# RWKV sample tile: masks of four samples per 32 partitions, state products on parts of the array, another order of the steps around tile 3

**Profiler page.** The page is one execution under the profiler, slowest core; times in us unless marked ns, Lnnn a source line. Parts: engine busy times, 40 slices in busy tenths (PEclk is TensorE's granted clock), DMA queues, the critical chain, the costliest instruction groups (busy, mean ns, idle before and its releaser), DMA issues.

```text
span 2876.8 us, 39746 instructions
## 1 busy us (share of the span) xinstructions
PE 2492.2 (87%) x15770; PEld 2105.4 (73%) x15770; DVE 1675.0 (58%) x1989; ACT 1126.1 (39%) x1370; POOL 361.8 (13%) x160
## 2 busy tenths in 40 slices
PE   5996798688779999969977986888499999999993
PEld 5995685434779999969965854348488888888883
DVE  6853765424433122158537654333589898989895
ACT  4441000353222112134420003632477777777773
POOL 2330000000133433323300000002100000000001
PEclk9996898696889999989978977968699999999997
DMA  4210311300122343122203113101699999999993
GB/s 148 78 61 15 126 52 51 117 27 23 37 91 91 104 148 110 60 94 83 63 16 126 52 51 109 34 16 52 265 420 400 384 380 386 379 387 378 386 371 119
DMA packets 115994, 452.27 MB, mean 157 GB/s; under 512 B 12834, under 2 KB 47522, under 8 KB 86370
## 3 DMA queue, kind: packets, MB, share of 16 engines
q1 hardware_dynamic: 110882, 431.92, 40.9%
q0 software_dynamic: 2624, 9.44, 1.0%
q10 hardware_dynamic: 2304, 8.39, 0.7%
HBM read 415.00 MB, written 42.95 MB: 159 GB/s over the span
## 4 chain that ended last, share of the span: by engine, by line
PE 78%; DVE 11%; ACT 4%; issue 2%; DMA 2%; POOL 1%; another core or an unknown queue 1%; DVEq 0%; SPq 0%; ACTq 0%; POOLq 0%; PEldq 0%
PE ps_buf L507 30%; PE ps_buf L2324 11%; PE ps_buf L2328 6%; PE ps_buf L2355 6%; PE ps_buf L2361 3%; PE ps_buf L1160 3%; PE ps_buf L1196 2%; ACT arena L1725 2%; PE ps_buf L1641 2%; PE ps_buf L1675 1%; PE ps_buf L1148 1%; PE ps_buf L1828 1%; DVE h_buf L571 1%; PE ps_buf L2339 1%; DVE xl_buf L575 1%
## 5 line engine op out<-in xcount | busy, mean ns | idle before, releaser
L507 PE MATMUL ps_buf<-xh_buf,whl_buf 128*128 128x288 f32 x3648 | 661.4, 302 | 77.9 <-POOLq L165 39.8
L2446 DVE TENSOR_TENSOR ring_lo<-ring,high_buf 128x2048 fp32r<-128x2048 f32 (+2 forms) x288 | 594.7, 2111 | 52.2 <-ACT high_buf L2402 50.0
L507 PEld LDWEIGHTS ps_buf<-xh_buf,whl_buf 128*128 128x128 f32 x3648 | 547.6, 191 | 91.0 <-issue 65.2
L2402 ACT CAST high_buf<-ring 128x2048 fp32r<-128x2048 f32 (+2 forms) x288 | 503.0, 1764 | 128.5 <-PE ps_buf L2328 68.9
L507 PE MATMUL ps_buf<-xl_buf,whl_buf 128*128 128x288 f32 x1824 | 396.9, 299 | 0.0
L495 POOL TENSOR_TENSOR whl_buf<-arena,whl_buf 128x1024 fp32r<-128x1024 f32 (+1 forms) x114 | 295.4, 2591 | 598.5 <-ACTq L165 597.8
L492 ACT CAST whl_buf<-arena 128x1024 fp32r<-128x1024 f32 (+1 forms) x114 | 124.7, 1094 | 493.2 <-PE ps_buf L507 474.9
L507 PEld LDWEIGHTS ps_buf<-xl_buf,whl_buf 128*128 128x128 f32 x1824 | 297.8, 192 | 0.0
L2324 PE MATMUL ps_buf<-high_buf,xbh_buf 128*128 128x512 f32 (+1 forms) x768 | 289.8, 377 | 5.3 <-ACT high_buf L2402 5.3
L2324 PE MATMUL ps_buf<-high_buf,xbl_buf 128*128 128x512 f32 (+1 forms) x768 | 288.4, 375 | 0.0
L2328 PE MATMUL ps_buf<-ring_lo,xbh_buf 128*128 128x512 f32 (+1 forms) x768 | 196.1, 377 | 0.0
(11 more groups left out here) (520 smaller groups left out, 3442.7 us busy)
## 6 DMA issues: line engine op xcount, KB each, us to landing
ring<-d_moe_up SPq DMA_DIRECT2D x128, 1024.0 KB, 7.7
ring<-d_moe_dn SPq DMA_DIRECT2D x80, 1024.0 KB, 7.3
ring<-d_moe_up SPq DMA_DIRECT2D x64, 768.0 KB, 6.7
arena<-d_w_in SPq DMA_DIRECT2D x54, 512.0 KB, 3.6
arena<-d_w SPq DMA_DIRECT2D x44, 512.0 KB, 3.6
arena<-d_w SPq DMA_DIRECT2D x16, 704.0 KB, 4.1
arena<-d_pages_c SPq DMA_DIRECT2D x64, 128.0 KB, 2.0
cols_buf<-d_w_out SPq DMA_DIRECT2D x16, 512.0 KB, 3.6
```

The costliest lines, as they stand in the source:

```text
L507: last = nc.tensor.matmul(ps_buf[0:rows, b + a_, 0:HALF], w, m[:, a_ * HALF:(a_ + 1) * HALF], start=start, stop=stop)
L2402: ac.copy(high_part(n), ring[:, 2048 * slot:2048 * slot + unit_cols(n % BLOCK_UNITS)])\
L2446: ve.tensor_tensor(low_part(n), ring[:, at:at + unit_cols(n % BLOCK_UNITS)], high_part(n).bitcast(F32), ALU.subtract).then_inc(S("moe_lo"), 1)
```

**Starting point.**

- median of 3 runs: 2880.74 us (2874.5 to 2887.06)
- the profiled execution's own time: 2879.0 us
- its span in the profile: 2876.8 us
- mean granted TensorE clock: 0.902
- TensorE matmul / weight load busy: 2492.2 us (87%) / 2105.4 us (73%)
- VectorE / ScalarE busy: 1675.0 us (58%) / 1126.1 us (39%)
- chain that ended last: PE 78%, DVE 11%, ACT 4%

**Computes.**

```python
def rwkv7_scan(r, w, k, v, kk, a, S0):
    def step(S, inp):
        rt, wt, kt, vt, kkt, at = inp
        sa = jnp.einsum('bhvk,bhk->bhv', S, kkt)
        S = S * wt[:, :, None, :] - sa[..., None] * (at * kkt)[:, :, None, :] + vt[..., None] * kt[:, :, None, :]
        return S, jnp.einsum('bhvk,bhk->bhv', S, rt)
    xs = tuple(jnp.moveaxis(t.astype(jnp.float32), 1, 0) for t in (r, w, k, v, kk, a))
    S, ys = lax.scan(step, S0.astype(jnp.float32), xs)
    return jnp.moveaxis(ys, 0, 1), S
...
    # the sparse part compresses keys and values of the cached pages: "hidden" in the kernel
    hid = jax.nn.silu(jnp.einsum('bcjgf,jfe->bcjge', blocks, cmp_w1))
```

**Change tried.**

1. `kmask` and `rmask` keep, for both pairs of heads at once, only the 32 token columns of the half that a sample lies in (2 x 8 x 32 instead of 8 x 64). The X and Y matmuls of a sample write 32 PSUM partitions, at partition 0 or 32, instead of 64.
2. `umask` and `vmask` hold four sample columns of 128 per pair of heads, with `seg4` as the mask. The state's add is 16 matmuls with 32 rows of weights, 64 output partitions and 256 columns, one head each, instead of 8 with 64 rows, 128 partitions and 512 columns. VectorE adds only the two diagonal blocks of each pair into the states.
3. The masks are made earlier in VectorE's order, without waits for their use. Tile 4's X moves ahead of tile 3's Y on TensorE, and tile 4 uses PSUM bank 3 in place of 6 for X and U.
4. `hidden_pe(1, 0)` follows Y of tile 4 directly, the state's add comes behind it, then `hidden_pe(1, 1)`, and only then the head norm's transposes. VectorE takes each hidden sum in the matching order.

```diff
-        rmask = sp3.take(NB, 64)
+        rmask = sp3.take(2, NB, 32)
...
-        kmask = cols_buf[:, 2048:2560].rearrange("p (b t) -> p b t", b=NB)
-        umask = cols_buf[:, 0:1024].rearrange("p (b c) -> p b c", b=NB)
-        vmask = cols_buf[:, 1024:2048].rearrange("p (b c) -> p b c", b=NB)
+        kmask = cols_buf[:, 2048:2560].rearrange("p (j b t) -> p j b t", j=2, b=NB)
+        umask = cols_buf[:, 0:1024].rearrange("p (j b c) -> p j b c", j=2, b=4)
+        vmask = cols_buf[:, 1024:2048].rearrange("p (j b c) -> p j b c", j=2, b=4)
...
             rw_u_pe(3)
+            rw_x_pe(4)
             rw_y_pe(3)
-            rw_x_pe(4)
             rw_u_pe(4)
             rw_y_pe(4)
-            rw_add_pe()
...
         def hidden_values_pe():
             pe = nc.tensor
-            pe.wait_ge(S("rw_tile"), len(TILES))
...
             hidden_pe(1, 0).then_inc(S("rw_hid"), 1)
+            rw_add_pe()
+            pe.wait_ge(S("rw_tile"), len(TILES))
+            pe.wait_ge(S("rw_state"), len(TILES))
+            hidden_pe(1, 1).then_inc(S("rw_hid"), 1)
             hn_pe(1)
-            hidden_pe(1, 1).then_inc(S("rw_hid"), 1)
             hn_pe(0)
...
+        def samples_pe(out, mask, j):
+            for b4 in range(4):
+                for r_ in range(2):
+                    b = 4 * r_ + b4
+                    nc.tensor.matmul(out[32 * r_:32 * r_ + 32, P * j:P * j + P], mask[:, j, b, :], S0s[:, j, b, :],
+                                     start=b4 == 0, stop=False)
...
         def rw_add_pe():
             pe = nc.tensor
-            n = TILES[4][1]
-            for j in range(2):
-                pe.wait_ge(S("rw_umask"), j + 1)
-                for g in range(2):
-                    o = ps_buf[:, 2 * j + g, 0:512]
-                    pe.matmul(o, TK[0:n, 4, P * j:P * j + P], umask[0:n, 4 * g:4 * g + 4, :], start=True, stop=False)
-                    last = pe.matmul(o, TK[0:n, 4, 256 + P * j:256 + P * j + P], vmask[0:n, 4 * g:4 * g + 4, :],
-                                     start=False, stop=True)
-                last.then_inc(S("rw_add"), 1)
+            for at, rows, sig in ((256, vmask, "rw_vmask"), (0, umask, "rw_umask")):
+                pe.wait_ge(S(sig), 1)
+                for j in range(2):
+                    for f in range(2):
+                        c = P * j + 64 * f
+                        for r_ in range(2):
+                            t = slice(32 * r_, 32 * r_ + 32)
+                            last = pe.matmul(ps_buf[64 * f:64 * f + 64, 2 * j + r_, 0:256], TK[t, 4, at + c:at + c + 64],
+                                             rows[t, j, :, 64 * f:64 * f + 64], start=at > 0, stop=at == 0)
+            last.then_inc(S("rw_add"), 1)
...
             rw_x_dve(v, 2)
+            rw_spread_dve(v, rmask, 1, "rw_rmask")
             rw_second_dve(v, 4, 0)
             rw_u_dve(v, 2)
             rw_levels_dve(v, (4,), (12,), {1: (rw_state_dve, 2), 2: (rw_x_dve, 3)})
+            rw_spread_dve(v, kmask, 0, "rw_kmask")
             rw_u_dve(v, 3)
+            rw_x_dve(v, 4)
             rw_state_dve(v, 3)
+            rw_tokens_dve(v, vmask, TK[0:64, 4, 512:768], "rw_vmask")
+            rw_u_dve(v, 4)
+            rw_tokens_dve(v, umask, XU[0:64, 1, :], "rw_umask")
             rw_samples_dve(v)
...
+        def rw_spread_dve(v, dst, which, sig):
+            same = tb("segbt").rearrange("p (b t) -> p b t", b=NB)[:, 0:4, 0:32].unsqueeze(1).to_broadcast([P, 2, 4, 32])
+            for j in range(2):
+                src = kr(j, 4, which, 64).rearrange("p (r t) -> p r t", r=2).unsqueeze(2).to_broadcast([P, 2, 4, 32])
+                v(nc.vector.tensor_tensor(dst[:, j].rearrange("p (r b) t -> p r b t", r=2), src, same, ALU.mult),
+                  *([S(sig)] if j else []))
+
+        def rw_tokens_dve(v, dst, src, sig):
+            nc.vector.wait_ge(S("rw_y"), 3)
+            for j in range(2):
+                v(nc.vector.tensor_tensor(dst[0:64, j], src[:, P * j:P * j + P].unsqueeze(1).to_broadcast([64, 4, P]),
+                                          seg4[0:64].unsqueeze(2).to_broadcast([64, 4, P]), ALU.mult), *([S(sig)] if j else []))
...
-            ve.wait_ge(S("rw_add"), 2)
+            ve.wait_ge(S("rw_add"), 1)
             for j in range(2):
-                for g in range(2):
-                    w = S0s[:, j, 4 * g:4 * g + 4, :]
-                    v(ve.tensor_tensor(w, w, ps_buf[:, 2 * j + g, 0:512].rearrange("p (b c) -> p b c", b=4), ALU.add))
+                for f in range(2):
+                    r_ = slice(64 * f, 64 * f + 64)
+                    w = S0s[r_, j, :, r_].rearrange("p (r b) c -> p r b c", r=2)
+                    v(ve.tensor_tensor(w, w, ps_buf[r_, 2 * j:2 * j + 2, 0:256].rearrange("p r (b c) -> p r b c", b=4), ALU.add))
...
                     rw_dve(v)
+                    eng.wait_ge(S("rw_hid"), 1)
+                    hidden_sum_dve(v, 2)
                     hn_dve(v, 1)
-                    for u in (2, 3):
-                        eng.wait_ge(S("rw_hid"), u - 1)
-                        hidden_sum_dve(v, u)
+                    eng.wait_ge(S("rw_hid"), 2)
+                    hidden_sum_dve(v, 3)
                     hn_dve(v, 0)
```

More of the change, by code:

```diff
@@ L320, in build @@
         ups = sm.take(2, 4)
+        seg4 = sm.take(4)
         sums = sm.take(2, 3, 8)
@@ L1231, in rw_ckb_act, with solve_bank @@
             ac.sem_inc(S("rw_ckb"), 1)
+        def samples_pe(out, mask, j):
[4 more added lines that the diff above has]
+                                     start=b4 == 0, stop=False)
+        def solve_bank(i):
+            return 6 if i < 4 else 3
         def rw_x_pe(i):
@@ L1235, in rw_x_pe @@
             t0, n = TILES[i]
+            bx = solve_bank(i)
             pe.wait_ge(S("rw_inv"), i + 1)
-            pe.wait_ge(S("rw_state"), i + 1)
-            if i == 4:
+            if i < 4:
+                pe.wait_ge(S("rw_state"), i + 1)
+            else:
                 pe.wait_ge(S("rw_state_in"), 16)
+                pe.wait_ge(S("rw_kmask"), 1)
             for j in range(2):
-                o = ps_buf[0:n, 6, P * j:P * j + P]
+                o = ps_buf[0:n, bx, P * j:P * j + P]
                 if i < 4:
@@ L1244, in rw_x_pe @@
                 else:
[L1245 to L1248, removed]
+                    samples_pe(ps_buf[:, bx, :], kmask, j)
                 for f in range(2):
                     c = P * j + 64 * f
-                    last = pe.matmul(ps_buf[0:n, 6, c:c + 64], M2[i][0:n, 2 * f + j, 0:n], TK[0:n, i, 512 + c:512 + c + 64],
+                    last = pe.matmul(ps_buf[0:n, bx, c:c + 64], M2[i][0:n, 2 * f + j, 0:n], TK[0:n, i, 512 + c:512 + c + 64],
                                      start=False, stop=f == 1)
@@ L1260, in rw_u_pe @@
                 q = (h % 2) * 2 + h // 2
-                last = pe.matmul(ps_buf[0:n, 6, 256 + 64 * h:256 + 64 * h + 64], Dt[i][0:n, q * n:q * n + n],
+                last = pe.matmul(ps_buf[0:n, solve_bank(i), 256 + 64 * h:256 + 64 * h + 64], Dt[i][0:n, q * n:q * n + n],
                                  XU[0:n, 0, 64 * h:64 * h + 64], start=True, stop=True)
@@ L1274, in rw_y_pe @@
                 else:
[L1275 to L1278, removed]
+                    pe.wait_ge(S("rw_rmask"), 1)
+                    samples_pe(ps_buf[:, 7, :], rmask, j)
                 if j == 0:
@@ L1405, in rw_x_dve @@
             nc.vector.wait_ge(S("rw_X"), i + 1)
-            v(nc.vector.tensor_copy(XU[0:n, 0, :], ps_buf[0:n, 6, 0:256]), S("rw_X_out"))
+            v(nc.vector.tensor_copy(XU[0:n, 0, :], ps_buf[0:n, solve_bank(i), 0:256]), S("rw_X_out"))
         def rw_u_dve(v, i):
@@ L1410, in rw_u_dve @@
             nc.vector.wait_ge(S("rw_U"), i + 1)
-            v(nc.vector.tensor_copy(XU[0:n, 1, :], ps_buf[0:n, 6, 256:512]), S("rw_U_out"))
+            v(nc.vector.tensor_copy(XU[0:n, 1, :], ps_buf[0:n, solve_bank(i), 256:512]), S("rw_U_out"))
         def rw_state_dve(v, i):
@@ L2637, in _ @@
                 g0(nc.vector.tensor_tensor(sel_h[:, :], n64[:, 0:4], ident[:, 64:68], ALU.add))
+                g0(nc.vector.tensor_tensor(seg4[0:64], tb("segsb", 64)[:, 0:4], tb("segsb", 64)[:, 4:8], ALU.add))
                 g0(nc.vector.memset(head_h[:, :], 0.0))
```

**Predicted.** The prediction took a serial TensorE and VectorE chain to bound the RWKV stage's last 60 us in each layer: 22 us gained less 7.5 us made serial, net 14.5 a layer, 29 in all, giving 2853 us, 8 in 10 between 2840 and 2868.

**After the run.** The edit saved 1.2% of the run time.

| | before | changed |
|---|---|---|
| median | 2881.87 us of 4 runs (2874.5 to 2887.06) | 2847.64 us of 4 runs (2841.93 to 2853.15) |
| ratio, 95% interval | | 0.9883 [0.9852, 0.9913] |
| span of the profiled execution | 2876.8 us | 2850.7 us |
| mean granted clock | 0.902 | 0.902 |

The account below looks back on a forecast made before the run.

Parts of the forecast that it names:

- sum of 14.5 us a layer: End of the RWKV stage, each layer: 22 us gained up to the second hidden product's end, less 7.5 us in series.
- serial part: Behind the second hidden product: VectorE's mixing, 6.5 us, formerly hidden, now in series; with the transposes some 7.5 us.
- The add's term: State add with masks, sample tile: 5 us for 18.7, a gain of 13.7 us a layer.
- Y's end: End of tile 4's Y, ahead of the first hidden product: near 436 instead of 442, a gain of 6 us.
- The first hidden product: TensorE product starting right after tile 4's Y: 9 us against 10.81.
- the terms listed: Up to the second hidden product's end: Y's end, add, first hidden product and removed 1.4 us transposes; taken as 22 us.
- The rival on the clock: Hidden products and add at clock 0.50 cost about 7, 8 and 2 us more: 2890 us; no separate chance given.

**Why the prediction was right, and where its terms were not.**

The forecast was 2853 us, in a range of 2840 to 2868; measured were 2847.64 us, a ratio of 0.9883 [0.9852, 0.9913]. Direction, range and size hold, the size in part by luck, as misses inside the sum cancelled. A sum of 14.5 us a layer was forecast, and the stage from the first tile's state to the next stage became 29.3 us shorter in both layers together (236.1 to 206.8 us), 14.65 a layer. That stage is read from one execution of each kernel, both at a mean clock of 0.902.

**The main cause** of the gain is that the sample tile's masks, state products and state add, which stood one after the other between TensorE and VectorE, became short or moved off the chain: from tile 3's state update to the start of the first hidden product the first layer took 35.3 us before (of them 21.9 at clock 0.50) and 7.3 us after. The two ends of the first number (start, duration, what):

```profile
425.55 0.43 DVE arena L1416
...
460.95 10.81 PE ps_buf L1196 x32
```

Not all of the 28 us is gain. The state's add now stands behind the first hidden product, 1.9 us, and tile 4's X stands ahead of tile 3's state, which comes 3.8 us later at equal clock; so at like clock some 22 us are left, and 7.6 us of them go back to the serial part below. The largest single piece is the state's add with its masks, 18.7 us before. With the new add alone in the kernel before, the first hidden product started 4.3 us after the end of Y and not 18.7, and the kernel took 13.9 us less (ratio 0.9957 [0.9938, 0.9977]). With the smaller masks and the X and Y products on parts of the array beside it, but with late masks, late X, and the new order of the end, it was 21.6 us less; the whole change gave 33 to 34 us. What lies between 13.9 and 21.6 us was not taken apart further. The last step, early masks and early X, moved about 1 us in the stage where the clock was equal, and runs of like mean clock (0.902 or 0.903) are 2849.32 to 2853.15 us with it and 2851.24 and 2851.43 us without it. The rest of the distance between those medians goes with the time at the lower clock.

**The add's term was mis-sized.** The prediction took 5 us in its place, from 6.9 us of columns one after the other, "less where quarters of the array overlap". Measured: 1.89 us, in both layers, so the term gave 2.9 us a layer more than forecast (16.6 us on average, 13.7 forecast). The 32 records of 256 columns start in fours 7 ns apart, and a new four every 216 ns, the distance at which records on one and the same part follow each other. Sorted so that four matmuls in a row used the same part, the same instructions took 4.63 us, and the kernel 8.2 us more between the medians, 5.6 us of it in the stage. The Trainium skill, TensorE: Matmul & The Clock Gate, Part 3 (Packing small matmuls — row/col tiling), states that small matmuls placed on different 32x32 tiles of the array run concurrently, and gives 3.07 times for four row tiles with 512 columns. The trace agrees with the first: four tiles of 32 rows by 64 columns (two along the rows, two along the columns) gave 6.9 / 1.89 = 3.7 times here.

**Y's end was missed.** It was read as 436 instead of 442 us, a gain of 6 us. From the first tile's state to the end of Y the two layers took 73.4 and 77.1 us before and 75.5 and 67.9 us after: 3.6 us a layer on average, and a loss in the first. The steps in it became shorter where the clock was equal, 16 records of X or Y from 1.96 to 1.00 us at clock 1.00 and from 3.67 to 1.85 us at 0.50. What was not reckoned with is, first, that the early X stands ahead of tile 3's Y and so delays tile 3's state (56.7 us from the first state to tile 3's before, 60.5 us in an execution with clock 1.00 over this piece, and 56.7 us again with the early masks and early X undone), and second, the clock: in the first profile it stood at 0.50 from 412.7 to 433.2 us, ahead of anything that the change makes faster. In a second profile the same happened in the other layer. Y's end thus gave 2.4 us a layer less than forecast, and the add 2.9 us more.

**Two smaller slips.** The first hidden product was to take 9 us against 10.81, a gain of 1.8 us, but 10.81 us is the first layer's number alone: the second layer took 9.45 us before, and the changed kernel 9.42 and 9.63 us, 0.6 us less on average. All of these are 8.17 us and what the clock of 0.50 at their start added: 2.5 us at 0.50 and 1.25 us more time in the changed kernel's first layer. And the terms listed (6, 13.7, 1.8 and 1.4 us) add up to 22.9 us, where the sum went on with 22. From the first state to the end of the second hidden product the layers became 17.6 and 26.9 us shorter, 22.2 us on average: the misses of -2.4, +2.9 and -1.2 us cancelled almost wholly.

**The serial part was right in size.** VectorE's mixing, 6.5 us, and the transposes were to stand behind the second hidden product and cost 7.5 us. From the end of that product to the next stage it was 4.5 us before and 12.1 us after in both layers: 7.6 us. Of it 1.3 us is the last transposes at the lower clock (2.74 us for 1.43), which was not in the sum, and without it the sum would be 6.3 us, so the 7.5 us was met in part by luck. With the old order of the end put back alone, TensorE waited 4.8 us for VectorE's final states in place of 5.9 us for the mixing, and the kernel took 5.4 us less, with intervals that overlap; its one run at a mean clock of 0.902 took 2852.32 us, among the changed kernel's 2849.32 to 2853.15. So this part of the change earns nothing, and that it costs something is not shown.

**The rival on the clock** had both hidden products and the add at 0.50 and the gain gone. Its price for the add, 2 us more, was too low by its own numbers: 5 us at full clock would be 10 at half. It did not come: the first hidden product took 9.42 and 9.63 us against 10.81 and 9.45, the second 8.17 in both kernels, and the add 1.89 us at clock 1.00. The clock did fall to 0.50 in the part that the change made serial, where TensorE waits for the mixing: from 467.3 us on, after the wait had begun at 464.5, and the last transposes ran at it. Between the two profiled executions the time at 0.50 in the whole kernel did not change (564 us before, 561 us after), and they are 26 us apart (2879.0 and 2853.15 us), so this much is not the clock's. The rest of the 34 us between the medians goes with the clock: four of eight runs of the changed kernel had a higher mean clock and took 2841.38 to 2845.40 us at 0.904 to 0.907, while runs of like clock (0.902 or 0.903) give about 27 us. Whether the change itself brings about the higher clock is open. The forecast, about 29 us less, stands between the two.

**What to carry to other kernels.**

Where small matmuls can be placed on different rows and columns of the array, issue them in turns over the parts and not sorted by part. Here that made 6.9 us of columns into 1.89 us on four parts, and 1.96 us into 1.00 on two, so a sum of columns taken one after the other was an upper bound only. When one piece of a chain shrinks, ask which engine carries the chain next: with the add alone made short, VectorE's head norm and state adds took the chain over, and a third of what was saved in the piece was lost, some of it to the lower clock behind the wait. Compare stages with the granted clock beside them, in more than one layer or execution, before a difference of 10 us in a stage of 100 is given to the order of the code, and set the times of whole runs beside their mean clock: medians of four runs differed here by up to 9 us where runs of like clock differed by 1 to 3.

**What the runs showed of the hardware that was not expected.**

- Four matmuls of 32 rows and 64 output partitions ran fully beside each other: 32 records of 256 columns in 1.89 us. Two of 128 rows and 32 output partitions did as well: 16 records of 128 columns in 1.00 us, where 64 output partitions took 1.96 us and the same 32 without turns 1.46.
- Sorted by part, the add still overlapped partly, 4.63 us where 32 times 216 ns are 6.9 us: a part's first record starts with the fifth of eight of the part before (447.744 and 447.738 us), while that part's last ones still wait for their turn.
- The same piece of work ran at clock 0.50 in one layer and at 1.00 in the other, and in the next execution the other way round: the stage took 107.1 and 99.7 us in one profile of the changed kernel, and 99.6 and 106.7 us in the next.
